# Interleaving the rows of four weight units in HBM

### What does this kernel compute?

```python
def hybrid_mixer(h, w_in, q_norm_g, w_uq, kv_norm_g, w_ukv, ..., w_glu, w_proj_attn, w_proj_ssm, w_out):
    z = h @ w_in
    ...
    q = (rms_norm(c_q, q_norm_g) @ w_uq).reshape(Bsz, S, N_HEADS, QK_HEAD)
    kv = (rms_norm(c_kv, kv_norm_g) @ w_ukv).reshape(Bsz, S, N_HEADS, QK_NOPE + V_HEAD)
    ...
    ssm = y * jax.nn.sigmoid(y @ w_glu)
    merged = jax.nn.sigmoid(g_attn) * (attn @ w_proj_attn) + jax.nn.sigmoid(g_ssm) * (ssm @ w_proj_ssm)
    return merged @ w_out

def peer_ffn(h, w_pq, sub_keys, u_tab, v_tab):
    q = (h @ w_pq).reshape(Bsz, S, PEER_HEADS, 2, PEER_KEY_HALF)
    ...
    u = u_tab[et]
    act = jax.nn.gelu(jnp.einsum('td,tkd->tk', xt, u))
    return jnp.einsum('tk,tkd->td', gt * act, v_tab[et])
```

### What does the change do?

The host puts the units in groups of four, pads the last group with units of zeros, and stores a group as 128 times four rows: the rows of four successive units that belong to one partition lie behind one another. A transfer of one unit then takes every fourth row. The units, their order, the slots and the waits stay as they are.

```diff
+TOGETHER = 4
...
+        def stream_unit(n):
+            return a["stream"][n // TOGETHER, :, n % TOGETHER, :]
...
-            sp.dma_start(ring[0][:], a["stream"][0]).then_inc(s_land[0], 16)
+            sp.dma_start(ring[0][:], stream_unit(0)).then_inc(s_land[0], 16)
...
-                    sp.dma_start(unit_slot(u)[:], a["stream"][n]).then_inc(s_land[HOME[u]], 16)
+                    sp.dma_start(unit_slot(u)[:], stream_unit(n)).then_inc(s_land[HOME[u]], 16)
...
-    return np.stack(units), kr
+    units += [np.zeros((P, SW), np.float32)] * (-len(units) % TOGETHER)
+    rows = np.stack(units).reshape(-1, TOGETHER, P, SW).transpose(0, 2, 1, 3)
+    return np.ascontiguousarray(rows), kr
```

### Where does the old version spend its time?

One profiled execution on the slowest core, in us unless ns is written; L12 is line 12 of the kernel. 1 busy time (PEld: TensorE's weight loads), 2 busy tenths in 40 slices (PEclk: granted clock), 3 DMA queues, 4 the chain that ended last, 5 costly groups with the idle time before them and its releaser, 6 DMA issues.

```text
span 615.9 us, 5738 instructions; the slowest of 8 cores (612.8 to 615.9 us)
## 1 busy us (share of the span) xinstructions
PE 395.7 (64%) x2200; PEld 158.7 (26%) x2200; DVE 217.6 (35%) x560; ACT 80.0 (13%) x152; POOL 204.3 (33%) x247
## 2 busy tenths in 40 slices
PE   0799679999899888786575658643106304502695
PEld 0544234356544335362010013222000000000042
DVE  6840000039795011100000020776998271074002
ACT  3601112100311352210010003011000000000000
POOL 2299898600055200000000000212544484386220
PEclk9999979999799999797665557775555555555598
DMA  8999999999999999999999999999999999999992
GB/s 230 336 338 337 329 345 333 340 322 336 338 336 335 333 324 335 346 329 341 334 338 337 338 340 335 334 337 325 328 325 325 334 335 334 343 327 333 339 336 93
DMA packets 28172, 200.72 MB, mean 326 GB/s; under 512 B 3401, under 2 KB 3529, under 8 KB 3826
## 3 DMA queue, kind: packets, MB, share of 16 engines
q1 hardware_dynamic: 18432, 131.89, 64.0%
q0 software_dynamic: 9216, 67.11, 32.5%
q10 hardware_dynamic: 498, 1.37, 0.7%
HBM read 200.10 MB, written 0.26 MB: 325 GB/s over the span
## 4 chain that ended last, share of the span: by engine, by line
DMA 36%; PE 31%; DVE 11%; issue 10%; POOL 10%; ACT 2%; DVEq 0%; ACTq 0%; POOLq 0%
DMA ring<-in_stream 27%; PE bank L1161 10%; DVE junk L1075 6%; PE bank L1149 6%; POOL ring L699 5%; DMA extra<-in_stream 5%; POOL extra L699 5%; PE bank L1171 5%; DMA extra<-in_experts_v,idx 2%; PE bank L1336 2%; PE bank L1251 1%; PE bank L1143 1%; DMA prm<-in_ssm_prm 1%; PE bank L1320 1%; PE bank L1120 1%
## 5 line engine op out<-in xcount | busy, mean ns | idle before, releaser
L699 POOL DMA_INDIRECT extra<-in_experts_u,idx x18 | 28.9, 1604 | 207.5 <-DVEq L1064 181.6
L1426 PE MATMUL bank<-ring,wd 128*32 128x512 f32 x160 | 36.9, 1015 | 46.9 <-DVE wd L1081 26.3
L1149 PE MATMUL bank<-ring,hT 128*32 128x512 f32 x376 | 52.2, 647 | 17.3 <-DMA ring<-in_stream 16.7
L1161 PE MATMUL bank<-ring,hT 128*128 128x512 f32 x128 | 59.3, 619 | 3.2 <-DMA ring<-in_stream 3.2
L1426 PE MATMUL bank<-extra,wd 128*32 128x512 f32 x96 | 18.0, 832 | 58.2 <-DMA extra<-in_experts_v,idx 31.9
L1075 DVE SCALAR_TENSOR_TENSOR junk<-ring,h_rep 128x2048 f32<-128x2048 f32 x14 | 32.1, 2292 | 40.9 <-DMA ring<-in_experts_u,idx 39.9
L1075 DVE SCALAR_TENSOR_TENSOR junk<-extra,h_rep 128x2048 f32<-128x2048 f32 x18 | 41.2, 2291 | 8.7 <-DMA extra<-in_experts_u,idx 8.0
L699 POOL DMA_INDIRECT ring<-in_experts_v,idx x20 | 35.3, 1766 | 24.4 <-issue 22.3
L1161 PEld LDWEIGHTS bank<-ring,hT 128*128 128x128 f32 x128 | 24.8, 198 | 35.7 <-issue 34.1
L820 DVE TENSOR_TENSOR ssm_m<-bank,bb_rows 128x512 f32<-128x512 f32 x16 | 10.3, 683 | 66.6 <-PE bank L1251 66.5
L699 POOL DMA_INDIRECT ring<-in_experts_u,idx x14 | 14.7, 1051 | 34.4 <-issue 29.6
(11 more groups left out here) (313 smaller groups left out, 646.2 us busy)
## 6 DMA issues: line engine op xcount, KB each, us to landing
ring<-in_stream SPq DMA_DIRECT2D x93, 1024.0 KB, 24.3
extra<-in_stream SPq DMA_DIRECT2D x29, 1024.0 KB, 33.5
x<-in_x SPq DMA_DIRECT2D x2, 1024.0 KB, 9.4
bc_in<-in_ssm_bc SPq DMA_DIRECT2D x1, 1024.0 KB, 15.8
keysT<-in_keysT ACTq DMA_DIRECT2D x1, 1024.0 KB, 11.2
ring<-in_kr SPq DMA_DIRECT2D x1, 512.0 KB, 24.2
ring<-in_experts_v,idx POOLq DMA_INDIRECT x20, 15.2
extra<-in_experts_u,idx POOLq DMA_INDIRECT x18, 15.1
```

Of the source, the lines that this page charges most:

```text
L699: pool.indirect_dma_start(out=slot(g)[:], out_offset=None, in_=a["experts_" + w], in_offset=at_).then_inc(s_gath[g % SLOTS], 16)
L1149: last = pe.matmul(o, source[stage](k), w[:, 512 * j:512 * (j + 1)], start=p == 0, stop=p == parts - 1)
L1161: last = pe.matmul(o[t][:], hT[:, 4 * p + j, t * P:(t + 1) * P], w[:, 512 * j:512 * (j + 1)], start=p == 0 and j == 0, stop=p == 3 and j == 3)
L1426: last = pe.matmul(acc[0][TO * c:TO * (c + 1), :], wd[b % 2][:, i, :], slot(g)[:, 512 * c:512 * (c + 1)], start=False, stop=n == PAIRS * P ...
```

### What were the times without the change?

| | |
|---|---|
| median of 3 runs | 616.71 us (616.7 to 619.89) |
| profiled execution | 617.74 us |
| span of its slowest core (core 4) | 615.9 us |
| spans of all cores | 612.8 to 615.9 us |
| TensorE matmul busy | 395.7 us (64%) |
| VectorE busy | 217.6 us (35%) |
| moved by DMA | 200.72 MB, mean 326 GB/s |

### What did the forecast say?

The prediction took the DMA engines to bound the kernel. With the weight stream at 394.2 us before and about 394 after, it added no change to the 615.9 us trace and forecast 616 us, between 607 and 621.

### What happened to the run time?

The kernel needs nearly the same time, 0.34% less.

The changed kernel took 615.77 us (median of 42 runs, 614.54 to 629.07) beside 617.77 us for the kernel before (42 runs, 616.39 to 629.01). The ratio is 0.9966 with a 95% interval of 0.9953 to 0.9979: inside half a per cent, but about 2 us faster.

A forecast was written before the change was run, and what follows sets the result against it.

The forecast's parts named there:

- The number and size of the reads stay: Weight stream: the change leaves 18432 packets and 131.89 MB; only the HBM address of each row moves.
- The DMA engines bound the kernel: Stretch where the weight stream is read alone: DMA engines busy throughout at 337 GB/s, TensorE for 56.81 of 85 us.
- A change of the read rate reaches the end almost in full: Weight stream: sooner weights let the queue start the next sooner, until the expert rows take over the engines; no size given.
- Gathers at any address ran as fast as the stream, so spread costs nothing: Gathers of 8 KB rows ran at 335 GB/s, like the stream; so the stream stays 394.2 us before, about 394 after.
- A later landing is hidden behind the other transfers: Weight stream: transfers land 24.3 us after issue, some eight in line, so a longer start of one read is hidden.
- The strongest way to the other side: Spread relieves shared HBM parts: stream at 346 GB/s takes 381 us, 13 less, giving 604 us; faster by over 0.5%: chance 0.29.
- The slower way: Stream at the gathers' 332 GB/s takes 5.9 us more, giving 623 us; slower by over 0.5%: chance 0.17.
- the sum: Stream time in the hardware queue: 394.2 us before, about 394 after, so the kernel stays at 616 us.

### Why the forecast of no change held, and where its reasons did not

**The main cause: the read rate of the weight stream is the same in both layouts.** From the 1,000th to the 15,000th row the stream took 347.1 us before and 347.2 us after. As DMA carries the kernel until the last gather, the time stayed within 0.5%: 615.77 us where 616 were forecast, 0.9966 (0.9953 to 0.9979) of before. That it came within 0.3 us of the forecast is luck: the kernel before measured 617.77 us beside it, about 1 us above the value that the forecast started from, and the change took 2 us off.

- *The number and size of the reads stay.* Right: 18432 packets and 131.89 MB in both, and 394.2 against 394.7 us of queue time.
- *The DMA engines bound the kernel.* Wrong. On one core alone the same kernel moved 416 GB/s in the stretch where it moves 337 with eight. The busy share, 1.00 in that stretch with eight cores and 1.01 with one, is the same at both rates, so an engine that waits for data counts as busy: the mean row took 390 ns with eight cores and 321 ns with one, the median row 309 and 312 ns. Something that the cores share bounds the stream, and so the address of a row can matter. The Trainium skill, in "HBM Reference", section "Specifications (TRN2)", gives two cores of a pair about 358 GB/s each and a core alone about 425; this case has 337 with eight cores streaming and 416 with one, both a little lower, which agrees with a shared bound. No run here let the two cores of one pair stream by themselves.
- *A change of the read rate reaches the end almost in full.* It does where the read gets slower: with the rows of a transfer 1 MB apart the same 14,000 rows took 487 us (mean of eight cores) in place of 347, and the kernel 156 us more. A faster read is held back in part: on one core alone the stream ended 53 us sooner (362 in place of 415 us), as TensorE was not done with the slots.
- *Gathers at any address ran as fast as the stream, so spread costs nothing.* The conclusion held for rows 32 KB apart, but by luck, as the inference was not sound: scattered rows say nothing of a regular pitch. With rows 1 MB apart the stream fell from 337 to 246 GB/s and the kernel took 768.8 us against 613.1; with rows 1016 KB apart it ran at 340 GB/s and took 612.5 us against 612.1. The Trainium skill says so of copies between HBM tensors, in "DMA: Bandwidth & Descriptors", section "Latency and other measured facts": a row pitch that is a large power of two slows the copies, and a few KiB of padding bring the rate back. The runs agree for reads into SBUF, with 246 GB/s at a pitch of 1 MB and 340 at one 8 KB shorter.
- *A later landing is hidden behind the other transfers.* It was not put to the test, as transfers landed 24.0 us after their issue, against 24.3.
- *The strongest way to the other side: the spread lifts the rate to 346 GB/s, 604 us.* It did not come; the rate stayed at 337. The slower way, 332 GB/s and 623 us, did not come either. The two were not counted from one base: the 13 us of the faster way start from the 394.2 us of the sum (335 GB/s), the 5.9 us of the slower one from 337 GB/s; from 394.2 us it would be 3.1 us.
- *The sum had no term for the 2 us that were gained.* In the traces the last report of the gathers came 1.5 us sooner, and 1.2 us of it is a smaller lag of the sixteen final reports behind the last one (3.5 us before, 2.3 after; 2.2 in a second trace of the change). Two units of padding without the interleave gained nothing (0.9996, 0.9980 to 1.0012), so the order of the rows does it. By what way is not shown. More even engines are not enough: contiguous units moved 64 KB against one another (lag 2.9 us) and rows 1016 KB apart (2.1 us) evened them as well, yet cores with a granted clock over 0.74 took 0.4 us more than in the kernel before (608.1 against 607.6, and 608.2 against 607.8), where the change took 1.1 us off (606.7 against 607.8). The 0.8 us that the first of the two gained in kernel time (0.9981, 0.9968 to 0.9995) came on cores at a lower clock. Rows 1016 KB apart had moved 133 MB 1.4 us later than the change, so a slightly slower read can hide what the smaller lag gives; no run separates the two. The Trainium skill, in "DMA: Bandwidth & Descriptors", section "The descriptor swizzle", has each engine serve a fixed set of partitions, as is needed if an engine that always reads the same places of each 1 MB is to fall behind; no run here shows which engine took a row.

### What carries over to other kernels?

Where all cores stream from HBM, the order in which whole 8 KB rows lie was worth little here, unless their pitch put every row of a transfer at one offset of 1 MB: check the pitch, and move it by one row if it is that large. A DMA share of 1.00 doesn't say that the engines are the limit; compare the mean row with the median one (390 and 309 ns with eight cores, 321 and 312 with one), or run one core alone. And when a kernel ends on a transfer, its last report sets that end, so look at how far apart the reports come, not at the mean rate only. Where a difference is a fraction of a per cent, look at the spans of the cores with an equal clock before giving it a cause.

### What did the runs show of the hardware?

- The loss from rows at one offset is large and sharp: 246 GB/s at a pitch of 1 MB, 340 GB/s at 1016 KB, with the same rows and packets. With the rows 1 MB apart the median row slowed as well, to 401 to 442 ns on the eight cores, where it was 309 ns.
- Unevenness builds up along a contiguous stream. Over the eight cores of the kernel before, the sixteen reports of a transfer came 2.9 to 4.2 us apart at 30 to 100 us, and 5.9 to 10.2 us apart at 300 to 420 us; one core alone had 1.4 and 2.0 us. A pause takes unevenness away: on the two cores of the changed kernel's trace that ran at a lower clock, the read fell to 224 and 222 GB/s in one slice, and the reports, 3.2 to 5.0 us apart just ahead of it, came 2.0 us apart behind it, with a final lag of 0.8 to 0.9 us.
- At equal mean rates the layouts differ in their slowest rows. One row in a hundred took over 1.01 to 1.06 us before, and over 0.91 to 0.93 us after on cores 2 to 7, while the mean was 389 to 391 ns and 391 to 392 ns.
